# One DMA instead of two for each half of the compression weights, and an earlier load of the constants

## The chip, the cores and the metric

The kernel runs on one core of one Trainium2 chip. TensorE (PE in the profile) multiplies, ScalarE (ACT) and VectorE (DVE) work elementwise, GpSimd (POOL) and SyncE (SP) issue DMAs here. A transfer runs on the DMA engines of the core, of which there are 16. The metric is the device time of one execution in microseconds, lower is better: before the change the median of three runs is 1111.73 us (1110.17 to 1115.11).

## The reference

The input is x (256 tokens by 1024 features, float32) and a conditioning vector c. Three layers follow each other, each a mixer and a feed-forward network, with a norm, a modulation computed from c and a gated residual around each. This is the part of the reference that the change touches, the "compressed" branch of the first mixer:

```
cmp_start = jnp.arange(n_cmp) * NSA_CMP_STRIDE            # 15 windows, stride 16, length 32
gidx = cmp_start[:, None] + jnp.arange(NSA_CMP_LEN)[None, :]
kc = jnp.einsum('bnlgd,lde->bnge', k_cmp[:, gidx] + cmp_pe[:, None, :], cmp_wk)
vc = jnp.einsum('bnlgd,lde->bnge', v_cmp[:, gidx] + cmp_pe[:, None, :], cmp_wv)
```

`cmp_wk` and `cmp_wv` are 32 x 64 x 64 each (512 KB), and both key-value groups g use the same one. `kc` and `vc` (15 x 64 for each group) feed a small softmax for each head, whose result is added to two other attentions of the same heads. The second block's rotary tables and the masks of the second mixer are constants.

## The kernel before

All weights are cut into 273 "units" of 128 x 1024 float32 (512 KB). SP loads unit p into slot `p % 6` of the buffer `raw`; ScalarE rounds it to a high part `wH` (L726), VectorE subtracts to get the low part `wL` (L1082), and TensorE multiplies high and low parts in three passes (L1646 to L1648). SP may load unit p only when the low part of unit p - 6 is done, since that one still reads the slot (semaphores `lo_ready0` to `lo_ready2`, by p modulo 3).

Beside the units there are the "jobs": 512 KB slices of the modulation matrices, loaded into `modbuf` (L578) and accumulated by VectorE (L547, L549). VectorE works through an order written out by hand, so a job that has not landed holds all that stands behind it on VectorE. SP's program too is one list: a wait in it holds every later load.

The first mixer ("ab") starts with the projections of units 0, 1 and 2, then the values of units 3 to 5 (`ab_values`, L1960 to L1966), the gates (a product of 24 rows, whose result VectorE copies out at L1391 and TensorE transposes at L2067), and the projections of units 6 and 7. On VectorE the low parts of units 7 and 8 stand ahead of the copy at L1391. Then follow 15 steps s. Each has scores (L1985, L1988), a minimum and subtraction on VectorE (L1351, L1353), exponentials on ScalarE, transposes (L2000) and products with the values. Step 0 holds `compress("cmpk", 0)` (L1916) and step 1 `compress("cmpv", 1)` (L1919): 128 matmuls each, over 32 positions and 2 groups.

Group 0 sits on partitions 0 to 63 and group 1 on 64 to 127, so the same 64 x 2048 weights are needed twice, in the two halves of `cw`. `cw` is a view of the tile `otok`, by which name the profile calls it. It holds one of the two weight sets at a time. The first is loaded once `h_ready` says that the first norm's output is complete (until then `otok` holds something else), the second once the first compress has ended (`misc_psum`, L632).

GpSimd loads `strips`, 8 DMAs of 256 KB from the bias table, at the same time as SP loads the first `cw`. The constants come in two DMAs: `con[:, 0:CONST_FIRST]` (213 KB) at the start, and `con[:, CONST_FIRST:]` (704 KB) in step 6; TensorE and VectorE wait for the second only after the first feed-forward network (L2137, L1467).

Of the kernel before, what the change touches and what calls it, by code (L numbers as in the profile page):

```python
# [33 lines left out]
HD = 64  # L34
H = 8
G = 2
# [3 lines left out]
NCMP, CLEN, CSTR = 15, 32, 16  # L40
# [27 lines left out]
CONST_FIRST = CONST["blockones"][0]  # L68
# [99 lines left out]
def build_program(nc, A):  # L168
    with ExitStack() as ctx:
        def sb(name, shape, dt=F32):  # L170
            return ctx.enter_context(nc.sbuf_tensor(name, shape, dt))

        def sem(name):
            return ctx.enter_context(nc.semaphore(name))
# [18 lines left out]
        cw = otok[:, :, :].rearrange("p q n -> p (q n)").rearrange("p (l e) -> p l e", e=HD)  # L193
# [10 lines left out]
        con = sb("con", [P, CONST_COLS])  # L204
# [46 lines left out]
        con_landed = sem("con_landed")  # L251
# [11 lines left out]
        cw_landed = sem("cw_landed")  # L263
# [104 lines left out]
        def ab_jobs(s):  # L368
            return min(JOBS_END["ab"], JOBS_END["start"] + (24 * (s + 1) + 13) // 14)
# [140 lines left out]
        def cls(p):  # L510
            return p % 3, p // 3 + 1
# [18 lines left out]
        def bcast(ap, shape):  # L530
            return ap.broadcast_to(shape)
# [24 lines left out]
        def _(sp):  # L556
            def load_unit(p, b=None, i=None):

                if p >= N_UNITS and i is None:
                    return  # L560
                c, n = cls(p)
                slot = p % RING
                if i is None:
                    if p >= RING:
                        sp.wait_ge(lo_ready[c], n - 2)
                    src = A["weights"][p]
                else:
                    sp.wait_ge(lo_ready[c], i * 2 + (n - 2))
                    src = A["weights"][bass.ds(i * RING + p, 1)].rearrange("o p n -> (o p) n")
                sp.dma_start(raw[:, slot, :], src).then_inc(raw_full[slot], 16)  # L570
# [19 lines left out]
            def jobs_upto(n):  # L590
                while Cursor.job < n:
                    load_job(Cursor.job)
                    Cursor.job += 1
# [19 lines left out]
                load_unit(p)  # L613
            sp.dma_start(hot_cmp, A["hot_cmp"]).then_inc(hot_landed, 16)
            sp.dma_start(par[:, PARAM_FIRST:], A["params"][:, PARAM_FIRST:]).then_inc(par_landed, 16)
            for p in range(6, 8):
                load_unit(p)

            sp.wait_ge(h_ready, 4)
            for g in range(G):  # L620
                sp.dma_start(cw[g * HD:(g + 1) * HD], A["cmp_w"][0]).then_inc(cw_landed, 16)
            for p in range(8, 12):
                load_unit(p)
            jobs_upto(JOBS_END["start"] + 2)
            for p in range(12, 14):
                load_unit(p)
            for s in range(AB_STEPS):
                if s == 1:

                    sp.wait_ge(misc_psum, misc["cmpk"] + 1)  # L630
                    for g in range(G):
                        sp.dma_start(cw[g * HD:(g + 1) * HD], A["cmp_w"][1]).then_inc(cw_landed, 16)  # L632
                if s == 6:
                    sp.dma_start(con[:, CONST_FIRST:], A["consts"][:, CONST_FIRST:]).then_inc(con_landed, 16)
                for e in AB_FILL[s]:
                    load_unit(e + RING)
                jobs_upto(ab_jobs(s))
# [999 lines left out]
        def _(pe):  # L1637
# [12 lines left out]
            def misc_free(name):  # L1650
                if misc[name] > 0:
                    pe.wait_ge(misc_taken, misc[name])
# [211 lines left out]
            def mod_products(qs):  # L1864

                for q in qs:
                    _, k, col = START_JOBS[q]
                    pe.wait_ge(start_full[q], 16)
                    for j in range(KT):
                        last = mm(start_bank(col, j), start_slots[q][:, j * P:(j + 1) * P],  # L1870
                                  bcast(cvec[:, 0, k:k + 1], [P, HD]),
                                  start=(j == 0 and q in (2, 9)), stop=False, skip_group_check=True)
                return last
# [30 lines left out]

            def compress(name, n):

                pe.wait_ge(cw_landed, 32 * (n + 1))
                pe.wait_ge(kpe_ready, n + 1)
                misc_free(name)
                win = pt[:, n, :].rearrange("p (l n) -> p l n", n=16)  # L1910
                for l in range(CLEN):
                    for g in range(G):
                        r = slice(g * HD, (g + 1) * HD)
                        w, x_ = cw[r, l, :], win[r, l, 0:NCMP]
                        if n == 0:
                            last = mm(bank[7 - g][r, 0:NCMP], w, x_, start=(l == 0), stop=(l == CLEN - 1),  # L1916
                                      skip_group_check=True)
                        else:
                            last = mm(bank[7 - g][0:NCMP, 0:HD], x_, w, start=(l == 0), stop=(l == CLEN - 1),  # L1919
                                      skip_group_check=True)  # L1920
                last.then_inc(misc_psum, 1)
# [82 lines left out]
            def ab_pv(s):  # L2004

                t, _, _, vcol = ab_heads(s)
                f = t if s < 8 else 4 + t
                first = s >= 8 or s % 2 == 0
                o = ab_o_bank(f)
                pe.wait_ge(pt_ready, 2 * s + 2)  # L2010
                if s == 2:
                    pe.wait_ge(misc_taken, misc["cscore"] + 1)
                if first and f >= 2:
                    pe.wait_ge(fT_ready, f - 1 if f < 4 else f)
                cols = [slice(i * HD, (i + 1) * HD) for i in range(2)]
                for i in range(2):
                    mm(o[cols[i], 0:S], vt[:, 0, vcol, cols[i]], pt[:, i, 0:S], start=first, stop=False,
                       skip_group_check=True)
                for i in range(2):
                    last = mm(o[cols[i], P:S], vt[:, 1, vcol, cols[i]], pt[:, i, S:3 * P], start=False, stop=(s >= 8),  # L2020
                              skip_group_check=True)
                    last.then_inc(pv_done, 1)
# [48 lines left out]
            for s in range(AB_STEPS):  # L2071
# [23 lines left out]
                if s < 2:  # L2095
                    compress("cmpk" if s == 0 else "cmpv", s)
# [152 lines left out]
            for s in range(H + 2):  # L2249
# [13 lines left out]
                if s >= 2:  # L2263
# [3 lines left out]
                    g = h // 4  # L2267
# [134 lines left out]
```

## Time and profile before

| | |
|---|---|
| median of three runs | 1111.73 us (1110.17 to 1115.11) |
| the profiled execution | 1111.73 us, span of its instructions 1109.9 us |
| TensorE busy | 1046.6 us, 94% of the span |
| VectorE busy | 760.0 us, 68% |
| ScalarE busy | 518.7 us, 47% |
| DMA | 229.12 MB, 206 GB/s on average over the span |

The span runs from the first instruction to the last; 1.8 us of the execution's time lie around it. Times in the rows are microseconds from the span's start. TensorE's share says that nearly everything is bound by it on average; the stretch that the change touches is the first tenth, from 30 to 120 us, and there the views by stretch count, not the average.

### The profile page before, as it was taken

How to read it: one execution, taken by the hardware profiler on the slowest of the kernel's cores; microseconds unless marked ns; L12 is line 12 of the kernel's file. 1: busy time of each engine (PE TensorE's matmuls, PEld its weight loads, DVE VectorE, ACT ScalarE, POOL GpSimd, SP SyncE). 2: the span in 40 equal slices, each digit the busy share in tenths (PEclk: the TensorE clock that was granted, in tenths of full speed). 3: DMA queues.
4: the chain of work that ended last, by engine and by line, in shares of the span. 5: the costliest groups of instructions: out<-in, count | busy, mean ns of one | idle time of the engine just before them, and what ended most of it. 6: DMA issues, size and time to landing. Idle time of an engine off the chain costs nothing.

```text
span 1109.9 us, 21157 instructions
## 1 busy us (share of the span) xinstructions
PE 1046.6 (94%) x8292; PEld 1002.1 (90%) x8292; DVE 760.0 (68%) x1161; ACT 518.7 (47%) x906; POOL 4.6 (0%) x14
## 2 busy tenths in 40 slices
PE   6999879999999989999999999998987999999995
PEld 5997669999999979889899999998966999999995
DVE  4757765777777666685577777756764567777784
ACT  2445763544444454464444444445532355555552
POOL 0100000000000000000000000000000000000000
PEclk9989889999999999999999999999965999999998
DMA  9966664488888718504188898754520526555641
GB/s 361 318 203 216 236 229 150 158 303 306 311 295 306 263 46 288 205 1 138 66 307 300 305 304 303 268 206 147 177 95 1 164 74 212 196 170 189 226 173 39
DMA packets 62837, 229.12 MB, mean 206 GB/s; under 512 B 7058, under 2 KB 7314, under 8 KB 62388
## 3 DMA queue, kind: packets, MB, share of 16 engines
q1 hardware_dynamic: 61988, 225.59, 58.8%
q0 software_dynamic: 640, 2.10, 0.8%
q8 instruction: 45, 0.74, 0.3%
q10 hardware_dynamic: 144, 0.52, 0.1%
q14 instruction: 20, 0.16, 0.0%
HBM read 226.62 MB, written 1.57 MB: 206 GB/s over the span
## 4 chain that ended last, share of the span: by engine, by line
PE 81%; DVE 9%; ACT 4%; DMA 2%; issue 2%; SPq 0%; DVEq 0%; ACTq 0%
PE bank L1646 22%; PE bank L1647 22%; PE bank L1648 22%; PE bank L1663 2%; DVE acc L549 2%; PE bank L1672 2%; PE bank L1664 2%; PE bank L2270 1%; DMA x<-in_xT 1%; DVE otok L1136 1%; DMA modbuf<-in_mod_w 1%; PE bank L1734 1%; PE bank L1764 1%; DVE hL L1130 1%; ACT wH L726 1%
## 5 line engine op out<-in xcount | busy, mean ns | idle before, releaser
L1646 PE MATMUL bank<-hH,wH 128*128 128x256 f32 x1576 | 453.1, 287 | 12.2 <-DVE hL L1130 10.9
L1647 PE MATMUL bank<-hL,wH 128*128 128x256 f32 x1576 | 447.6, 284 | 0.0
L1648 PE MATMUL bank<-hH,wL 128*128 128x256 f32 x1576 | 447.5, 284 | 0.0
L1082 DVE TENSOR_TENSOR wL<-raw,wH 128x1024 fp32r<-128x1024 f32 x273 | 326.2, 1222 | 136.9 <-ACT wH L726 136.4
L1646 PEld LDWEIGHTS bank<-hH,wH 128*128 128x128 f32 x1576 | 304.2, 193 | 19.9 <-issue 15.3
L726 ACT ACTIVATE wH<-raw 128x1024 fp32r<-128x1024 f32 x273 | 273.4, 1049 | 79.6 <-PE bank L1648 61.3
L1647 PEld LDWEIGHTS bank<-hL,wH 128*128 128x128 f32 x1576 | 304.3, 193 | 0.2
L1648 PEld LDWEIGHTS bank<-hH,wL 128*128 128x128 f32 x1576 | 304.0, 193 | 0.0
L1646 PE MATMUL bank<-aH,wH 128*128 128x256 f32 x560 | 161.4, 288 | 2.1 <-DVE aL L1263 2.1
L1647 PE MATMUL bank<-aL,wH 128*128 128x256 f32 x560 | 160.6, 287 | 0.0
L1648 PE MATMUL bank<-aH,wL 128*128 128x256 f32 x560 | 160.5, 287 | 0.0
L1646 PEld LDWEIGHTS bank<-aH,wH 128*128 128x128 f32 x560 | 109.8, 196 | 3.1 <-issue 3.1
L1647 PEld LDWEIGHTS bank<-aL,wH 128*128 128x128 f32 x560 | 109.9, 196 | 0.0
L1648 PEld LDWEIGHTS bank<-aH,wL 128*128 128x128 f32 x560 | 109.7, 196 | 0.0
L820 ACT ACTIVATE sn<-bank 128x256 f32<-128x256 f32 x44 | 16.9, 384 | 112.4 <-PE bank L1648 112.4
L835 ACT ACTIVATE aH<-sn 128x256 fp32r<-128x256 f32 x66 | 27.6, 418 | 64.4 <-DVE sn L1261 64.4
L1263 DVE TENSOR_TENSOR aL<-sn,aH 128x256 fp32r<-128x256 f32 x66 | 28.1, 426 | 33.6 <-ACT aH L835 33.6
L549 DVE SCALAR_TENSOR_TENSOR acc<-modbuf,par,acc 128x1024 f32<-128x1024 f32 x30 | 38.4, 1281 | 10.2 <-DMA modbuf<-in_mod_w 9.4
L747 ACT ACTIVATE sq<-x 128x512 f32<-128x512 f32 x28 | 17.5, 629 | 36.2 <-DVE x L1161 15.6
L830 ACT ACTIVATE sn<-pr 128x256 f32<-128x256 f32 x22 | 9.2, 418 | 53.3 <-DVE pr L1255 53.3
L825 ACT ACTIVATE pr<-bank,par 128x256 f32<-128x256 f32 x44 | 22.4, 559 | 19.9 <-PE bank L1648 19.9
L775 ACT ACTIVATE proj<-bank 128x256 f32<-128x256 f32 x35 | 13.3, 381 | 39.2 <-PE bank L1648 39.0
(295 smaller groups left out, 1133.1 us busy)
## 6 DMA issues: line engine op xcount, KB each, us to landing
raw<-in_weights SPq DMA_DIRECT2D x273, 512.0 KB, 4.8
modbuf<-in_mod_w SPq DMA_DIRECT2D x83, 512.0 KB, 5.1
modbuf<-in_w_ada SPq DMA_DIRECT2D x48, 512.0 KB, 5.1
strips<-bias_table POOLq DMA_DIRECT2D x8, 256.0 KB, 6.8
otok<-in_cmp_w SPq DMA_DIRECT2D x4, 512.0 KB, 8.9
raw<-in_mod_w SPq DMA_DIRECT2D x2, 512.0 KB, 4.7
otok<-in_mod_w SPq DMA_DIRECT2D x2, 512.0 KB, 10.1
sn<-in_mod_w SPq DMA_DIRECT2D x2, 512.0 KB, 12.1
```

The lines of the kernel that those rows point to most:

```text
L549: ops.scalar_tensor_tensor(out=dst, in0=src, scalar=cc[:, k:k + 1], in1=dst, op0=ALU.mult, op1=ALU.add).then_inc(mod_used, 1)
L726: nc.scalar.activation(wH[:, slot, :], raw[:, slot, :], ACT.Copy).then_inc(hi_ready[c], 1)
L825: last = nc.scalar.activation(pr[:, t % 2, n * S:(n + 1) * S], bk[:, n * S:(n + 1) * S], ACT.Identity, bias=row[:, 4 * n + 3:4 * n + 4], s ...
L835: nc.scalar.activation(aH[:, t % 2, :], sn[:, t % 2, S:2 * S], ACT.Copy).then_inc(aH_ready, 1)
L1082: V.tensor_tensor(wL[:, slot, :], raw[:, slot, :], wH[:, slot, :].bitcast(F32), ALU.subtract).then_inc(lo_ready[c], 1)
L1263: V.tensor_tensor(aL[:, t % 2, :], sn[:, t % 2, S:2 * S], aH[:, t % 2, :].bitcast(F32), ALU.subtract).then_inc(aL_ready, 1)
L1646: mm(out, lhs_h, rhs_h, start=start, stop=False, skip_group_check=True)
L1647: mm(out, lhs_h, rhs_l, start=False, stop=False, skip_group_check=True)
L1648: return mm(out, lhs_l, rhs_h, start=False, stop=stop, skip_group_check=True)
L1663: mm(bank[6][:, 0:S], ones, buf[:, 0:S], start=(b == 0), stop=False, skip_group_check=True)
L1664: mm(bank[6][:, 0:S], ones, buf[:, S:2 * S], start=False, stop=(b == 3), skip_group_check=True).then_inc(sq_used, 1)
L1672: last = mm(bank[7][:, j:j + P], mod_column(m, j), ones, start=True, stop=True, skip_group_check=True)
```

## The change

Each half of the compression weights comes in one DMA to 128 partitions, whose source names the 64 x 2048 block twice by a leading dimension of size 2 and step 0 (`G` is 2, `HD` 64, `CLEN` 32; `bcast` calls `broadcast_to`). `compress` waits for 16 counts where it waited for 32. The load of unit 7 goes behind the first of these DMAs, the 704 KB of constants go from step 6 to between units 11 and 12, and the first two jobs go behind units 12 and 13.

```diff
             sp.dma_start(par[:, PARAM_FIRST:], A["params"][:, PARAM_FIRST:]).then_inc(par_landed, 16)
-            for p in range(6, 8):
+            load_unit(6)
+
+            sp.wait_ge(h_ready, 4)
+            sp.dma_start(cw, bcast(A["cmp_w"][0].unsqueeze(0), (G, HD, CLEN, HD))).then_inc(cw_landed, 16)
+            for p in range(7, 12):
                 load_unit(p)
-
-            sp.wait_ge(h_ready, 4)
-            for g in range(G):
-                sp.dma_start(cw[g * HD:(g + 1) * HD], A["cmp_w"][0]).then_inc(cw_landed, 16)
-            for p in range(8, 12):
+            sp.dma_start(con[:, CONST_FIRST:], A["consts"][:, CONST_FIRST:]).then_inc(con_landed, 16)
+            for p in range(12, 14):
                 load_unit(p)
             jobs_upto(JOBS_END["start"] + 2)
-            for p in range(12, 14):
-                load_unit(p)
             for s in range(AB_STEPS):
                 if s == 1:
                     sp.wait_ge(misc_psum, misc["cmpk"] + 1)
-                    for g in range(G):
-                        sp.dma_start(cw[g * HD:(g + 1) * HD], A["cmp_w"][1]).then_inc(cw_landed, 16)
-                if s == 6:
-                    sp.dma_start(con[:, CONST_FIRST:], A["consts"][:, CONST_FIRST:]).then_inc(con_landed, 16)
+                    sp.dma_start(cw, bcast(A["cmp_w"][1].unsqueeze(0), (G, HD, CLEN, HD))).then_inc(cw_landed, 16)
...
-                pe.wait_ge(cw_landed, 32 * (n + 1))
+                pe.wait_ge(cw_landed, 16 * (n + 1))
```

On SP, from the load of unit 6 to that of unit 15, this stood in a row before (the `raw` rows are units 6, 7, 8 and so on; `x2` means two equal ones; the names in brackets are the semaphores waited for):

```order
L570 DMA raw<-in_weights 128x1024 [waits lo_ready0]
L570 DMA raw<-in_weights 128x1024 [waits lo_ready1]
L621 DMA otok<-in_cmp_w 64x2048 [waits h_ready]
L621 DMA otok<-in_cmp_w 64x2048
L570 DMA raw<-in_weights 128x1024 [waits lo_ready2]
...
L578 DMA modbuf<-in_mod_w 128x1024 x2
L570 DMA raw<-in_weights 128x1024 [waits lo_ready0]
...
L632 DMA otok<-in_cmp_w 64x2048 [waits misc_psum]
L632 DMA otok<-in_cmp_w 64x2048
```

And after the change the same stretch of SP reads so:

```order
L570 DMA raw<-in_weights 128x1024 [waits lo_ready0]
L619 DMA otok<-in_cmp_w 128x1x2048 [waits h_ready]
L570 DMA raw<-in_weights 128x1024 [waits lo_ready1]
...
L622 DMA con<-in_consts 128x1408
L570 DMA raw<-in_weights 128x1024 [waits lo_ready0]
L570 DMA raw<-in_weights 128x1024 [waits lo_ready1]
L578 DMA modbuf<-in_mod_w 128x1024 x2
L570 DMA raw<-in_weights 128x1024 [waits lo_ready2]
L630 DMA otok<-in_cmp_w 128x1x2048 [waits misc_psum]
```

Units 7 to 14 now all stand behind the first `cw` load, and the jobs behind units 12 and 13. The destination is 128 rows in one piece. The other engines' lists are the same instructions in the same order; TensorE's wait for `cw_landed` alone has another value.

## Rows read from the trace of the kernel before

**Rows 1.** The page: span, busy time of engines, chain of work by engine.

```profile
span 1109.9 us, 21157 instructions
PE 1046.6 (94%) x8292; PEld 1002.1 (90%) x8292; DVE 760.0 (68%) x1161; ACT 518.7 (47%) x906; POOL 4.6 (0%) x14
PE 81%; DVE 9%; ACT 4%; DMA 2%; issue 2%; SPq 0%; DVEq 0%; ACTq 0%
```

**Rows 2.** Stretches: bounds, length, busy time and count by engine, PEclk, DMA share, GB/s.

```profile
20.00:24.00 4.00, 4.00 (x19) 3.43 (x19) 2.36 (x3) 1.33 (x3) 0.00 (x0) 1.00 1.03 419
36.00:40.00 4.00, 4.00 (x38) 4.00 (x36) 0.45 (x2) 0.89 (x3) 0.41 (x1) 1.00 1.03 405
44.00:48.00 4.00, 4.00 (x36) 4.00 (x35) 4.00 (x4) 3.75 (x7) 0.00 (x0) 1.00 1.01 243
60.00:64.00 4.00, 4.00 (x37) 3.66 (x36) 2.17 (x3) 3.75 (x5) 0.00 (x0) 1.00 1.02 404
72.00:76.00 4.00, 4.00 (x97) 3.87 (x97) 3.83 (x7) 2.22 (x9) 0.00 (x0) 1.00 0.02 4
80.00:84.00 4.00, 4.00 (x22) 4.00 (x22) 2.30 (x9) 1.86 (x8) 0.00 (x0) 0.55 1.00 235
115.00:121.00 6.00, 5.87 (x25) 3.54 (x26) 3.31 (x11) 3.06 (x9) 0.00 (x0) 0.50 0.94 352
```

**Rows 3.** SP's timeline: start, duration, line, out<-in, count.

```profile
1.20 0.89 SPq L585 DMA_DIRECT2D raw<-in_mod_w  x2
2.14 0.34 SPq L598 DMA_DIRECT2D strips<-in_rel  x1
2.52 0.35 SPq L599 DMA_DIRECT2D con<-in_consts  x1
2.91 0.43 SPq L585 DMA_DIRECT2D otok<-in_mod_w  x1
43.40 1.20 SPq L621 DMA_DIRECT2D otok<-in_cmp_w  x2
78.05 1.11 SPq L632 DMA_DIRECT2D otok<-in_cmp_w  x2
79.83 0.92 SPq L578 DMA_DIRECT2D modbuf<-in_mod_w  x2
```

**Rows 4.** Single DMAs at 1.7, 2.1, 2.5 and 2.9 us: KB, us to landing.

```profile
raw<-in_mod_w SPq DMA_DIRECT2D x1, 512.0 KB, 5.3
...
strips<-in_rel SPq DMA_DIRECT2D x1, 102.0 KB
con<-in_consts SPq DMA_DIRECT2D x1, 213.0 KB, 7.3
otok<-in_mod_w SPq DMA_DIRECT2D x1, 512.0 KB, 8.2
```

**Rows 5.** Single DMAs at 43.4, 44.0, 78.6 and 91.0 us, the same columns.

```profile
otok<-in_cmp_w SPq DMA_DIRECT2D x1, 512.0 KB, 10.7
otok<-in_cmp_w SPq DMA_DIRECT2D x1, 512.0 KB, 13.7
otok<-in_cmp_w SPq DMA_DIRECT2D x1, 512.0 KB, 7.1
modbuf<-in_mod_w SPq DMA_DIRECT2D x1, 512.0 KB, 3.6
```

**Rows 6.** TensorE's timeline; in brackets idle time before it, and its releaser.

```profile
9.49 3.75 PE L1886 MATMUL bank<-strips 34*128 34x256 f32 x8 [9.49 <-DMA strips<-in_rel]
65.81 0.30 PE L2067 MATMUL bank<-con,sq 24*128 24x24 f32 x2
73.58 4.43 PE L1916 MATMUL bank<-pt,otok 64*64 64x15 f32 x128
85.74 3.75 PE L1919 MATMUL bank<-otok,pt 64*15 64x64 f32 x128 [1.33 <-DMA otok<-in_cmp_w]
90.56 0.60 PE L1988 MATMUL bank<-proj 64*128 64x256 f32 x4
115.13 0.90 PE L2000 MATMUL bank<-con,pr 128*128 128x128 f32 x3 [2.71 <-ACT pt L952]
```

**Rows 7.** Timelines of ScalarE and VectorE, the same columns.

```profile
59.81 1.06 ACT L726 ACTIVATE wH<-raw 128x1024 fp32r<-128x1024 f32 x1 [9.37 <-DMA raw<-in_weights]
...
60.90 1.23 DVE L1082 TENSOR_TENSOR wL<-raw,wH 128x1024 fp32r<-128x1024 f32 x1 [3.88 <-ACT wH L726]
63.06 0.41 DVE L1391 COPY sq<-bank 24x256 f32<-24x256 f32 x1 [0.93 <-PE bank L1648]
89.64 2.67 DVE L549 SCALAR_TENSOR_TENSOR acc<-modbuf,par,acc 128x1024 f32<-128x1024 f32 x2 [7.27 <-DMA modbuf<-in_mod_w]
93.28 0.29 DVE L1351 CUSTOM_DVE_ANT_0 sn<-bank,strips 128x128 f32<-128x128 f32 x1
115.97 1.28 DVE L549 SCALAR_TENSOR_TENSOR acc<-modbuf,par,acc 128x1024 f32<-128x1024 f32 x1 [0.99 <-DMA modbuf<-in_mod_w]
```

## The prediction

> **What bounds the kernel now.** I read the page first: TensorE is busy 94% of the span and 81% of the chain that ended last [rows 1]. Time lost ahead of the feed-forward networks is therefore not won back; they start later by what the first mixer loses. Then the stretches to 121 us, since all moved DMAs but one lie there [rows 2]. The reader is to see three things. Where plain 128-partition loads run alone, the DMA engines move 404 to 419 GB/s. With the strips (44 to 48 us) and with a `cw` load (80 to 84 us) they are as busy but move 243 and 235 GB/s. And from 72 to 76 us they move nothing, because SP waits for the first compress before it may load the second `cw`. So the first `cw` load has slack: issued at 43.40, its second DMA landed 13.7 us after its issue at 44.0, so at 57.7, and it is used at 73.58 [rows 3, 5, 6]. The second has none: issued at 78.05, landed 7.1 us after 78.6, so at 85.7, and TensorE had stood 1.33 us for it. VectorE stood 7.27 us for the job two places behind it, which landed at 89.6 [rows 3, 5, 7].
>
> **Where I look for the cost: one DMA on how many engines?** The source of the new DMA has size 2 outermost, its destination 128. The trace holds one DMA whose outermost count does not divide by 16: `rel`, 34 rows. Issues and landings around it [rows 3, 4]: the 512 KB ahead of it landed at 1.67 + 5.3 = 7.0 us, the 213 KB behind it at 9.8, the next 512 KB at 11.1. `rel` has no landing time in the view (the only one), but TensorE, which waited for it alone, started at 9.49 [rows 6]. So 102 KB took about 2.4 us where 512 KB take 1.3. Sixteen engines at 412 GB/s, the middle of those, give 25.7 GB/s each; 104 thousand bytes in 2.4 us are 43 GB/s, which is close to two engines' share of 51, and 34 has no divisor up to 16 but 1 and 2. The new DMA's counts, 2 and 128, have 2 as their largest common divisor. I take it that it runs on two engines.
>
> The Trainium skill says this outright: DMA: Bandwidth & Descriptors, section "Why a DMA increments its semaphore by 16 and not by 1", has the number of engines chosen as the largest one up to 16 that divides the slowest dimension, other than 1, of both sides, and its "Rules for kernel authors" name a leading zero-stride broadcast as the case that is confined to few engines. The `rel` rows agree with it. The skill's SBUF page, SBUF — State Buffer, section "Door 1: The DMA port swizzle", would speak for the change instead: 64 partitions reach half the ports, and the 235 GB/s of the old `cw` load agree. By that page alone the new load would take its full rate, which is the second rival below.
>
> **The change part by part.**
>
> *First load.* 1,048,576 bytes over two engines of 25.7 GB/s are 20.4 us (ends 20.0 and 24, the latter by `rel`'s 43 GB/s). It is issued at 43.4 as before. The strips' 2.1 MB share the engines with it until about 49 (44 to 48 us at 243 GB/s), so that it starts in earnest between 45 and 51; I take 48. It lands at 68.4, still ahead of 73.58. What is behind it is what counts. Each of units 7 to 11, the constants, units 12 and 13 and the jobs has a sixteenth of its bytes on each of these two engines, and landings follow the order of issue in every row that I read. So unit 7 lands at 69.7 and unit 8 at 71.0 (1.3 us each). Unit 8 landed at 59.8 before [rows 7]. VectorE does the low parts of 7 and 8 ahead of the gates' copy: 71.0 + 1.06 (high part) + 1.23 (low part) + 0.41 (copy) + 0.2 = 73.9, and TensorE's transpose L2067, at 65.81 before, waits for that: 8.1 us. Nothing covers it, as TensorE's next projection stands behind the transpose. Later units come every 1.3 us and the jobs at about 81, which is ahead of the shifted need.
>
> *The clock.* After TensorE had stood 2.7 us at 112 to 115 the granted clock was 0.50, the 1.2 GHz level, for the six microseconds to 121 [rows 2, 6]. At that level 22 matmuls ran in 4 us where 37 do at full clock [rows 2]. A stand of 8 us brings the same: the 24 matmuls of unit 7 take 4.4 us and not 2.6. That is 1.8 us (ends 0 and 3). The first compress ends 9.9 us late, and SP issues the second `cw` at 88.0.
>
> *Second load.* A lone 512 KB job lands after 3.6 us, of which 1.3 are transfer [rows 5], so 2.3 us are fixed. 20.4 + 2.3 = 22.7 us after the issue, where it was 7.65. Unit 15 and job 2 follow at 1.3 each: job 2 lands 25.3 us after the issue, where it was 11.6. That is 13.7 us more, and VectorE has nothing before it that it could do. TensorE starts its 128 matmuls at 22.7. Before, from their start at 85.74 to the end of the scores at 91.16 it was 5.4 us, so at full clock the scores are done at 28.1, while VectorE with two jobs and a weighing reaches L1351 at 25.3 + 3.64 = 28.9 (89.64 to 93.28 before). At the low clock, after 16 us of standing, the 3.75 us become up to 6.3, and TensorE is the later one by 1.8. I take 0.9 of that: 14.6 for the second load.
>
> *What is saved.* One issue of about 0.55 us twice, inside the longer landing. The 704 KB leave step 6: the queue there is shorter by 1.8 us, and VectorE's 0.99 us for a job at 115.97 [rows 7] may go, though the chain runs over TensorE and ScalarE there: 0, with ends 0 and -1. In their new place they stand behind unit 11 and delay unit 12 by 1.8 us; it is used after the shifted projections, so nothing. Moving the two jobs costs nothing for the same reason.
>
> Sum: 8.1 + 1.8 + 13.7 + 0.9 = 24.5 us. The profiled execution was 1111.73 us (span 1109.9 and 1.8 around it), which is also the median of the runs. Forecast 1136.2. Own range: the start of the first load (-3 to +3), the clock at both places (-2.7 to +2.1), the engines' rate (-0.8 to +7.2), -1 for the constants: all at once is unlikely, so 1129 to 1144.
>
> **The rivals.**
>
> *Two engines, but nothing queues behind them* (the later DMAs' sixteenths find their way past). Against it are the landings in order of issue. The first load would then be hidden by its slack, and of the second TensorE's wait alone would remain: landing at 22.7 after 78.05, scores at 28.1, so L1351 at 106 and up to 2.6 later, where it was 93.28. 13 to 15 us: 1126.
>
> *Sixteen engines at full rate* (not slower, the other side). If the destination's 128 alone sets the spread, 1 MB takes 2.6 us and lands 4.9 us after its issue, not 7.65. Job 2 comes 4.9 + 2.6 = 7.5 us after it in place of 11.6, TensorE's 1.33 us go, its scores are done at 89.8 and VectorE reaches L1351 3.4 us sooner; the first load gives back 2.2 us of queue and the constants take 1.8. For it speaks that the old load demonstrably ran at half rate; against it `rel`. It decides if TensorE never stands longer than before at L1919. 1108.3, which is within 0.5%.
>
> *Two engines that get in each other's way.* In the old `cw` load the engines moved 235 GB/s for all their being busy [rows 2], 0.58 of the full rate. Should the two meet the same limit, each load takes 35 us: 24.5 + 2 x 14.8 = 54, so 1166. Against it: `rel`, which ran near its two engines' full share.
>
> **How the numbers follow.** The forecast has 0.78, nothing queueing 0.05, sixteen engines 0.13, two in each other's way 0.04. 1136.2 is the likeliest. The range goes down to the first rival and leaves out the second and the last (0.17) and little of the forecast's own tail: 1126 to 1146. What a measurement of this kernel can tell from no change is about 0.5%, 5.6 us: slower by more than that is 0.86 (the forecast and the two rivals on its side, less 0.01), within it 0.12, faster by more 0.02.
>
> **What would show it.** In the changed kernel the DMA share should stand near 2/16 = 0.13 at some 50 GB/s for 15 us or more, twice: up to 68 us and between about 91 and 110 us. The new `cw` rows should have no landing time, as `rel` has none. TensorE should stand about 8 us ahead of L2067 and about 15 ahead of L1919 (1.33 before), ScalarE some 20 us for unit 7, and PEclk should be 0.50 after both. The first step is wrong if the second load lands within 8 us of its issue; the step on queueing if ScalarE gets unit 8 before 65 us; the sum if the networks behind change their length, which a later stretch of equal work would show.

## The result and the profile after

The changed kernel took 1149.08 us in the median of four executions (1145.94, 1148.99, 1149.17, and one of 2003.06 for which no cause was found) against 1113.42 us of the kernel before, run beside it. The ratio is 1.0305, with a 95% interval of 1.0245 to 1.0365; it is taken from the fast executions alone and leaves out the one of 2003.06. The forecast was 1136.2, its range 1126 to 1146. The loss is 35.6 us (profiled execution 1147.28 against 1111.73), where 24.5 were forecast. The direction held, and so did the two engines and the queue behind them; the forecast put at nothing what the loads queued behind take from the two engines.

The page of the changed kernel, the lines that answer to [rows 1] (the last is the chain that ended last, by engine):

```profile
span 1145.5 us, 21155 instructions
PE 1048.4 (92%) x8292; PEld 1004.1 (88%) x8292; DVE 760.2 (66%) x1161; ACT 518.4 (45%) x906; POOL 4.6 (0%) x14
PE 78%; DVE 8%; DMA 7%; ACT 4%; issue 2%; SPq 0%; DVEq 0%; ACTq 0%
```

The work of the engines is the same to a few us. What has grown is the DMA part of the chain, from 2% to 7%. The chain of waits of the changed kernel, between 39 and 128 us, shows where (start, duration, what). Left out are "issue" rows of 0.02 to 0.04 us and, at the dots, matmuls of 0.1 to 0.5 us, among them scores, and ScalarE's copy of a projection:

```profile
42.82 0.64 SPq L619
43.51 35.27 DMA raw<-in_weights
78.80 1.07 ACT wH L722
79.89 1.23 DVE wL L1078
81.14 1.22 DVE wL L1078
82.36 0.33 DVE sq L1387
82.74 0.41 PE bank L2063 x2
...
92.14 3.86 PE bank L1912 x128
96.00 0.02 issue
96.02 24.68 DMA otok<-in_cmp_w
120.70 0.04 issue
120.75 5.27 PE bank L1915 x128
```

Two DMAs fill 60 of the 78 us from 43 to 121. The first piece is not the compression weights themselves but unit 7, issued right behind them: it needed 35.27 us, and the whole program hung on it. Then come its high part, the low parts of units 7 and 8, the gates' copy and the transpose at 82.74, which stood at 65.81 before [rows 6]. The second piece is the second `cw`, 24.68 us after its issue; before, the second of its two DMAs landed 7.1 us after its own issue [rows 5].

Timelines of the changed kernel, with the idle time ahead and what ended it, answer to [rows 6, 7]:

```profile
78.80 1.06 ACT L722 ACTIVATE wH<-raw 128x1024 fp32r<-128x1024 f32 x1 [31.07 <-DMA raw<-in_weights]
82.74 0.41 PE L2063 MATMUL bank<-con,sq 24*128 24x24 f32 x2 [17.44 <-DVE sq L1387]
120.75 5.27 PE L1915 MATMUL bank<-otok,pt 64*15 64x64 f32 x128 [19.39 <-DMA otok<-in_cmp_w]
123.22 2.67 DVE L549 SCALAR_TENSOR_TENSOR acc<-modbuf,par,acc 128x1024 f32<-128x1024 f32 x2 [23.58 <-DMA modbuf<-in_mod_w]
127.71 0.29 DVE L1347 CUSTOM_DVE_ANT_0 sn<-bank,strips 128x128 f32<-128x128 f32 x1 [0.88 <-PE bank L1984]
```

The last row is the subtraction of step 2's scores, at 93.28 before [rows 7]. I use it as the mark of how far the first mixer has come: 34.4 us late, nearly all of the 35.6. That the two are so close is in part chance. The low part that starts at 465.11 us in the kernel before starts 33.9 us later here, and the one at 524.19 us before starts 36.6 us later: 2.7 us are lost in between, where the granted clock was 0.83 here (499 to 519 us) and 1.00 before. The last experiments come back to this stretch; 1.2 us of it are made up further on.

The same kernel by stretches (columns as in [rows 2]):

```profile
54.00:56.00 2.00, 2.00 (x14) 2.00 (x13) 1.30 (x2) 0.00 (x0) 0.00 (x0) 1.00 0.25 84
66.00:68.00 2.00, 0.00 (x0) 0.00 (x0) 0.00 (x0) 0.00 (x0) 0.00 (x0) 1.00 0.95 303
72.00:78.00 6.00, 0.00 (x0) 0.00 (x0) 0.00 (x0) 0.00 (x0) 0.00 (x0) 0.50 0.12 51
84.00:86.00 2.00, 2.00 (x11) 2.00 (x11) 1.93 (x5) 1.08 (x3) 0.00 (x0) 0.50 1.02 413
98.00:100.00 2.00, 2.00 (x12) 2.00 (x11) 1.57 (x5) 1.43 (x7) 0.00 (x0) 0.50 0.95 338
106.00:120.00 14.00, 0.00 (x0) 0.00 (x0) 0.00 (x0) 0.00 (x0) 0.00 (x0) 0.50 0.13 52
```

From 106 to 120 us no engine computes, the DMA engines are busy at 0.13, two sixteenths, and move 52 GB/s: 26 each, the share of one engine at full rate. So the load runs on two engines. The rows at 66 and 98 us show something else that the forecast had not counted: while the two work on `cw`, the other fourteen take the DMAs queued behind (all sixteen together move 303 to 338 GB/s), finish their parts of them, and stand.

### The profile page after: what moved, and what is told of

It reads as the page before. It is cut to its first block, busy times and chain, and to the rows that moved or that the text cites. A ratio compares the mean times of both kernels' runs of the same rounds, so it can differ in the third digit from the quotient of the medians.

```text
span 1145.5 us, 21155 instructions
## 1 busy us (share of the span) xinstructions
PE 1048.4 (92%) x8292; PEld 1004.1 (88%) x8292; DVE 760.2 (66%) x1161; ACT 518.4 (45%) x906; POOL 4.6 (0%) x14
## 4 chain that ended last, share of the span: by engine, by line
PE 78%; DVE 8%; DMA 7%; ACT 4%; issue 2%; SPq 0%; DVEq 0%; ACTq 0%
PE bank L1642 21%; PE bank L1644 21%; PE bank L1643 21%; DMA raw<-in_weights 3%; DMA otok<-in_cmp_w 2%; PE bank L1659 2%; PE bank L1668 2%; PE bank L1660 2%; DVE acc L549 2%; PE bank L2266 1%; DMA x<-in_xT 1%; DVE otok L1132 1%; PE bank L1730 1%; DVE wL L1078 1%; PE bank L1760 1%
## 5 line engine op out<-in xcount | busy, mean ns | idle before, releaser
L816 ACT ACTIVATE sn<-bank 128x256 f32<-128x256 f32 x44 | 16.9, 384 | 112.4 <-PE bank L1644 112.4
L743 ACT ACTIVATE sq<-x 128x512 f32<-128x512 f32 x28 | 17.5, 630 | 36.3 <-DVE x L1157 15.6
L1760 PE MATMUL bank<-con 128*128 128x128 f32 x248 | 30.4, 276 | 0.0
```

Source lines behind the costliest of these rows:

```text
L1760: mm(bk[:, 384:512], ident, ones, start=True, stop=True, skip_group_check=True)
```

## The experiments

All edits are against the changed kernel unless it is said otherwise. Medians are set beside those of the kernel before, run on the same chip.

### The shape or the order?

**Rows of 128.** The array in device memory holds the block twice, and the DMA is a plain copy of 128 rows. The host writes the array before the launch.

```diff
-            sp.dma_start(cw, bcast(A["cmp_w"][0].unsqueeze(0), (G, HD, CLEN, HD))).then_inc(cw_landed, 16)
+            sp.dma_start(cw, A["cmp_w"][0]).then_inc(cw_landed, 16)
```

> The changed kernel, but the input array holds the 64 x 2048 block twice, so that source and destination of each cw load are both 128 rows. Same bytes to the core, same order. Theory (the load runs on as many engines as divide both outermost counts, here 16): the second load lands 4.9 us after its issue, TensorE does not stand ahead of the second compress, 1108 to 1110 us. Rival (the moved loads are what costs, or the size of one DMA): it stays above 1130.

Measured: 1110.70 us against 1112.47, ratio 0.998 (0.9952 to 1.0009), a little above the 1108 to 1110 expected and far below the rival's 1130. The same bytes to the same place, after the same order of issues: the loss is gone. The row of its second `cw` DMA (KB, us to landing):

```profile
otok<-in_cmp_w SPq DMA_DIRECT2D x1, 1024.0 KB, 4.8
```

**The new loads in the old order of DMAs** (the kernel before, with only the two broadcast loads put in):

```diff
-                    for g in range(G):
-                        sp.dma_start(cw[g * HD:(g + 1) * HD], A["cmp_w"][1]).then_inc(cw_landed, 16)
+                    sp.dma_start(cw, bcast(A["cmp_w"][1].unsqueeze(0), (G, HD, CLEN, HD))).then_inc(cw_landed, 16)
```

> The kernel before with nothing changed but the two broadcast loads; unit 7, the constants and the jobs stay where they were. Theory: unit 8 still stands behind the first load, so nearly the whole loss is there, 1142 to 1148 us, with DMA share 0.12 for 15 us or more after each load. Rival (moving unit 7 and the 704 KB behind the load is a main part of the loss): under 1130.

Measured: 1148.41 us, ratio 1.0332 (1.0306 to 1.0358), at the upper end of what was expected. Its TensorE timeline at the transpose:

```profile
82.76 0.40 PE L2065 MATMUL bank<-con,sq 24*128 24x24 f32 x2 [17.83 <-DVE sq L1389]
```

**The new order of DMAs with the old loads** (each `cw` again by two DMAs of 64 rows, wait for 32):

```diff
-                pe.wait_ge(cw_landed, 16 * (n + 1))
+                pe.wait_ge(cw_landed, 32 * (n + 1))
```

> The changed kernel with its new order of loads, but with two 64-partition DMAs for each half as before. Theory: the order alone costs nothing, 1110 to 1114 us. Rival (order): 1120 or more.

Measured: 1112.80 us, ratio 0.9997 (0.9969 to 1.0026). VectorE's timeline has the old wait for the job, 7.30 us, and the old mark within 0.3 us [rows 7]:

```profile
89.39 2.67 DVE L549 SCALAR_TENSOR_TENSOR acc<-modbuf,par,acc 128x1024 f32<-128x1024 f32 x2 [7.30 <-DMA modbuf<-in_mod_w]
...
93.03 0.29 DVE L1349 CUSTOM_DVE_ANT_0 sn<-bank,strips 128x128 f32<-128x128 f32 x1
```

Together the three say that the whole loss is the broadcast shape. Moving the constants, unit 7 and the jobs is worth nothing that these runs can measure, which is to about 0.3%, or 3 us.

### How long is the load itself?

The new load has no landing time in the view, as the prediction said of `rel`. So the next kernel makes it visible: SP waits for the landing before it issues anything else.

```diff
             sp.dma_start(cw, bcast(A["cmp_w"][0].unsqueeze(0), (G, HD, CLEN, HD))).then_inc(cw_landed, 16)
+            sp.wait_ge(cw_landed, 16)
...
+                    sp.wait_ge(cw_landed, 32)
```

> The changed kernel, with SP waiting for each cw load to land before it issues anything behind it, so the other 14 engines have nothing to do meanwhile. The loads took about 28 and 24 us where two free engines would need 20.4 + 2.3. Theory (loads running beside them on the other engines slow the two down): the second load lands 22 to 23 us after its issue, the first about 70 us from the start, TensorE's gates' transpose comes at 77 and not at 82.7, 1141 to 1146 us in all. Rival (two engines are this slow by themselves): the first load still ends at 77 and the whole comes out 3 to 5 us above the changed kernel, over 1150.

Measured: 1145.00 us, ratio 1.0304 (1.0277 to 1.0331). SP's timeline, the issues of `cw` and the first that follows each:

```profile
44.53 0.65 SPq L619 DMA_DIRECT2D otok<-in_cmp_w  x1
73.14 2.34 SPq L570 DMA_DIRECT2D raw<-in_weights  x5
...
94.55 0.54 SPq L631 DMA_DIRECT2D otok<-in_cmp_w  x1
116.65 0.33 SPq L570 DMA_DIRECT2D raw<-in_weights  x1
```

And two stretches of it:

```profile
54.00:72.00 18.00, 13.01 (x92) 12.47 (x91) 3.01 (x4) 0.00 (x0) 0.00 (x0) 1.00 0.13 52
98.00:114.00 16.00, 0.43 (x4) 0.22 (x2) 0.14 (x1) 0.38 (x1) 0.00 (x0) 0.65 0.13 53
```

Alone, the second load needs 22.1 us, within 0.6 of the forecast's 22.7. The first, with only GpSimd's strips beside it, needs 28.6 (27.9 in the next kernel, where nothing differs up to there; 28.3 in the mean), so the strips cost it about 6.2 us. In the changed kernel it needed 34.7 (worked out below, from unit 7's landing). The transpose comes at 80.57 and not at the expected 77, in part because `cw` was issued 1.7 us later here than in the changed kernel (44.53 against 42.82); counted from that issue it comes 3.9 us sooner than there. Holding back everything else for 28.6 and 22.1 us does not make the kernel slower than the changed one, so what stands behind the load gains nothing from being issued early.

The trace holds every DMA packet with its duration, and shows the slowing directly. Each `cw` load is 128 packets of 8 KB, nearly always two of them at a time. In the held kernel, from 98 to 114 us, nearly every one took 309 ns, which is 26.5 GB/s. In the changed kernel, between 56 and 72 us, when weights and constants landed beside them, they took 412 to 470 ns in the mean of each 4 us, and 311 ns from 72 us on, when the fourteen stood. The second load's took 402 to 455 ns until 108 us and 311 after.

**Is it the core's memory or the device memory that the others contend for?** To the held kernel, four DMAs of 512 KB from device memory to device memory are added, issued right behind the second load, before SP waits:

```diff
+                    for n in range(4):
+                        sp.dma_start(A["scratch"][n], A["weights"][20 + n]).then_inc(scratch_done, 16)
                     sp.wait_ge(cw_landed, 32)
```

> As the kernel that holds SP until each cw load has landed, but four DMAs of 512 KB from HBM to an unused place in HBM are issued right behind the second load. The second load took 22.1 us with nothing beside it and about 24.3 with 2 MB of loads to the core's memory beside it. If those disturb it by writing to the same part of the core's memory, it takes 22 us here; if they disturb it in reading from HBM or in what the engines share, 24 us or more.

Measured: 1148.35 us in one run. SP's timeline again:

```profile
91.78 0.54 SPq L632 DMA_DIRECT2D otok<-in_cmp_w  x1
92.36 2.57 SPq L634 DMA_DIRECT2D scratch<-in_weights  x4
114.34 0.33 SPq L571 DMA_DIRECT2D raw<-in_weights  x1
```

22.6 us, 0.5 more than alone. The other engines were busy with it (94 to 96 us: share 0.99, 385 GB/s in the stretches), so neither their being busy nor traffic in device memory slows the two by more than that. Nor do the parts that stand behind on the two engines themselves get ahead: 2 MB more would have a sixteenth, 131 KB, on each, 5 us at 25.7 GB/s. In the changed kernel four DMAs of 512 KB stood behind the second load too (units and jobs), and it needed 24.7 us. What differs there is that they write to the core's memory, as `cw` does. That is where I put the contention; it is an inference from these two kernels, as no run wrote to chosen partitions only.

**Four copies instead of two.** In the held kernel the outermost size becomes 4, for both loads. The kernel then has the first 32 rows of each weight set four times and leaves out the other 32, so its output is not the reference's; the bytes and the destination are the same:

```diff
+                    sp.dma_start(cw, bcast(A["cmp_w"][1][0:32].unsqueeze(0), (4, 32, CLEN, HD))).then_inc(cw_landed, 16)
+                    sp.wait_ge(cw_landed, 32)
```

> As the holding kernel, but the source is the first 32 rows of each weight set, named four times (outermost size 4 in place of 2). The data are other ones, the bytes and the destination the same. Theory (as many engines as divide both outermost counts): four engines, and the second load lands 2.3 + 10.2 = 12 to 13 us after its issue, DMA share 0.25 meanwhile. Rival (any repeated source takes the same slow way): 22 us and 0.13 as with two.

Measured: 1133.52 us in one run. SP's timeline and one stretch of the second load:

```profile
85.13 0.56 SPq L631 DMA_DIRECT2D otok<-in_cmp_w  x1
102.87 0.33 SPq L570 DMA_DIRECT2D raw<-in_weights  x1
```

```profile
90.00:100.00 10.00, 0.00 (x0) 0.00 (x0) 0.00 (x0) 0.00 (x0) 0.00 (x0) 0.66 0.25 72
```

The share is now 0.25, four engines: their number follows the outermost size, here and at 2. But the load takes 17.7 us where 12 to 13 were expected. With the 2.3 us fixed taken off, 1,048,576 bytes in 15.4 us are 68 GB/s, 17 for each engine and not 25.7. That is a mean: between 90 and 100 us half of the packets took 420 ns or more and one in twenty 619 or more, twice the 309 of the undisturbed ones. So four engines do get in each other's way, and two don't. The Trainium skill has a reason, SBUF — State Buffer, section "Door 1: The DMA port swizzle (why `[64,N]` ≈ `[32,N]`)": each of partitions 0 to 31 shares its port with the one 32 above it, and so does each of 64 to 95. With shares of 32 partitions two engines that keep step would write to the same ports; with shares of 64 each has its own half. By that rule each would fall to half, an estimate of 12.8 GB/s; the run gave 17, so it agrees in direction, and the old `cw` load, 235 GB/s into 64 partitions with all engines busy [rows 2], agrees too. No run here shows which ports were used, and none rules out that four engines which read the same block of device memory disturb each other there.

### How much is each of the two loads?

**Broadcast for the first only, and for the second only.** The other load is two DMAs of 64 rows again. TensorE's wait in the first of the two kernels (in the second it is `32 + 16 * n`):

```diff
-                pe.wait_ge(cw_landed, 16 * (n + 1))
+                pe.wait_ge(cw_landed, 16 + 32 * n)
```

> The changed kernel with the second half loaded by two 64-partition DMAs again. Theory: what the first load costs, 18 us at the end of the first compress, stays until the end, and the second behaves as before: 1128 to 1132 us.

> The changed kernel with the first half loaded by two 64-partition DMAs again. Theory: TensorE stands some 15 us ahead of the second compress and nothing else changes: 1127 to 1131 us. With the previous kernel this should add up to the changed kernel's 35 us; if the two were to share a cause further back they would add up to more or to less.

Measured: 1132.26 us (ratio 1.0175, 1.0143 to 1.0208) with the first, just above what was expected, and 1130.16 (1.0171, 1.0144 to 1.0198) with the second. The mark in VectorE's timeline, of the first kernel and then of the second:

```profile
110.78 0.29 DVE L1348 CUSTOM_DVE_ANT_0 sn<-bank,strips 128x128 f32<-128x128 f32 x1
```

```profile
109.98 0.29 DVE L1348 CUSTOM_DVE_ANT_0 sn<-bank,strips 128x128 f32<-128x128 f32 x1 [0.73 <-PE bank L1985]
```

17.5 and 16.7 us late: together 34.2, against 34.4 with both. The two losses add up at the mark (the ratios' excesses, 0.0346 in sum against 0.0305, agree within their intervals), so neither load's delay covers the other's.

### Is the load at full width worth anything?

In the kernel with rows of 128 the mark stands at 88.93 us, 4.35 earlier than before, yet its time is that of before. Of the 4.35, 1.1 are there when the second load is issued (76.97 against 78.05), and 3.3 are gained behind it. Four runs ask where the 4 us go: the 128-row loads in the old order of DMAs, and then second profiles of the kernel before and of both 128-row kernels.

```diff
-            for g in range(G):
-                sp.dma_start(cw[g * HD:(g + 1) * HD], A["cmp_w"][0]).then_inc(cw_landed, 16)
+            sp.dma_start(cw, A["cmp_w"][0]).then_inc(cw_landed, 16)
```

> The kernel before in its old order of loads, with nothing changed but that the input array holds the block twice and each cw load is one DMA of 128 rows. Theory: the second load lands 4.9 us after its issue and VectorE reaches the scores of step 2 3 to 4 us earlier; of that 1 to 4 us reach the end: 1108 to 1111 where before is 1112. Rival (the order of the loads was the source of the 4 us gained at 89 us in the changed order): no gain at 89 us.

Measured, in 12 executions: 1111.96 us against 1112.27, ratio 1.0001 (0.9981 to 1.002). The expected gain of 1 to 4 us did not show. Its profiled execution was the fastest seen, 1105.72 us, and the other eleven lay between 1107.64 and 1116.75. The mark is early in the old order too, so the lead comes from the load and not from the order:

```profile
89.42 0.29 DVE L1349 CUSTOM_DVE_ANT_0 sn<-bank,strips 128x128 f32<-128x128 f32 x1
```

For the second profiles only a comment is added to the code:

```diff
+# second look
```

> The kernel before, profiled a second time. In the 128-row kernels the scores of step 2 come 4 us earlier than in the one profile of before, and yet their times are the same within 0.2%. If stretches at the 1.2 GHz level that fall at random times take the gain back, this profile has the scores of step 2 at 93 us again, and a span that differs from 1109.9 by a few us through such stretches alone, likely between 410 and 480 us. If something systematic takes it back, this profile is the same as the first within 1 us throughout.

> The 128-row kernel in the old order, profiled a second time (its first profile has a span of 1103.9 us, low among its runs). Random clock: scores of step 2 at 89 us again, the end anywhere between 1103 and 1113 us by the sum of its stretches at 1.2 GHz. Systematic: the lead of 4 us is lost at one and the same place in this and in the next kernel.

> The 128-row kernel in the new order, profiled a second time (in its first profile the lead of 4 us was lost at 476 to 480 us beside 13.7 us at 1.2 GHz, where the profile of before has none). Random clock: the lead is lost elsewhere or not at all. Systematic: again at 476 us.

Measured, one run each: 1114.06 us (before), 1108.26 (rows of 128, old order), 1110.21 (rows of 128, new order). The same stretch in the second profile of the kernel before and then in that of rows of 128 in the new order (PEclk is the third number from the end):

```profile
465.00:485.00 20.00, 18.49 (x86) 15.46 (x86) 11.81 (x32) 9.09 (x24) 0.00 (x0) 0.66 0.08 26
```

```profile
465.00:485.00 20.00, 20.00 (x103) 17.68 (x104) 13.40 (x41) 10.11 (x28) 0.00 (x0) 0.67 0.01 1
```

In the first profile of before the granted clock was 1.00 there, with 132 matmuls where these have 86 and 103. Two low parts of the same units, on either side of this stretch, tell what that costs. In the kernel before they start at 465.11 and 524.19 us in its first profile and at 463.07 and 527.82 in its second, so one and the same program needs 5.7 us more between them in one execution than in another. In the four profiles of 128-row kernels the granted clock was 1.00 and 0.83 (old order, first and second profile) and 0.66 and 0.67 (new order); against the first profile of before they lost 0.0, 2.7, 5.8 and 5.6 us there. So the place is always the same, and what is lost at it follows the clock: none at 1.00, 2.7 us at 0.83, near 5.7 at 0.66. What decides the clock there is not shown; it is not the change, as the kernel before has both ends.

The mark of the kernel before stood at 92.63 us in its second profile, against which the four are 2.9 to 3.7 us early. The low part ahead of the stretch still comes early in all four, by 4.1 to 7.0 us against the first profile of before and by 2.1 to 4.9 against the second. One profile of each kernel can't tell such a gain from what the clock does near 470 us. The 12 executions can: their interval allows a gain of at most 0.2%, 2 us. Where the rest of the lead goes stays open.

## Why the prediction was wrong

**What bounds the kernel, and how many engines.** Right. TensorE waited where it was said to, what was lost in the first mixer was not won back (34.4 us late at the mark, 33.9 at 465 us, 35.6 at the end), and the share of 0.12 to 0.13 at 51 to 53 GB/s says two engines. The inference from `rel`, one DMA of 102 KB, carried it. The view of the changed kernel shows no landing for the new loads either.

**The failed step: the length of the first load.** The forecast had it land at 68.4, 25.0 us after its issue: 4.6 lost to the strips and 20.4 at full rate. In the changed kernel unit 7 landed at 78.8; with 1.3 us for its own part the load itself landed at about 77.5, 34.7 us after its issue at 42.82. The trace's packets agree: the last of `cw` ended at 77.08, and in the held kernel SP went on 0.46 us after the last one. Of the 9.7 us missing, 3.3 are there in the two kernels where SP holds back the rest (28.3 in the mean): alone the load takes 22.1 and not 20.4, since the fixed part, 2.3 us, was counted for the second load and forgotten for the first, and the strips cost 6.2, not 4.6. The other 6.4 (34.7 less 28.3) are the loads queued behind, on the other fourteen engines, which stretched the packets of `cw` from 309 ns to over 400. The prediction took two engines at their full share for untouchable by the rest: in its sum this term stood at nothing, without a reason. The third rival, 1166, had held engines that get in each other's way to be possible and gave it 0.04; it looked at the two among themselves, where there was none, and not at the fourteen. The transpose was thus 16.9 us late (82.74 against 65.81), where 8.1 were forecast.

**The queue behind.** Right: when the first of the two engines had done its last packet of `cw`, at 76.08, its next was a 4 KB packet, the size of a unit's; unit 7 landed at 78.8, the low parts of 7 and 8 stood ahead of the gates' copy, and the kernel that issues nothing meanwhile is no slower. The first rival (nothing queues, 1126) falls with it. Its other half, that the old slack would hide the first load, falls as well: the load at 77.5 would have been late for the first compress at 73.58 [rows 6].

**The clock.** Right in kind, 0.7 us too much. It fell during the stand (72 to 78 us at 0.50) and was still 0.50 from 84 to 86; the first compress ended 18.0 us late, 1.1 more than the transpose (1.8 forecast). The low clock itself was sized well: from the transpose to the start of the compress it took 9.4 us and 7.8 before, 1.6 more. The compress then ran 0.6 us shorter than before (3.86 against 4.43), at clock 1.00 (92 to 96 us) where the kernel before had 0.84 (74 to 78 us); the forecast had taken it as of the same length.

**The second load.** 24.7 us to its use (22.7 forecast, 22.1 alone): four loads of 512 KB stood behind it, on the fourteen, and stretched its packets too. Job 2 was there 27.2 us after the issue (25.3 forecast). The mark came 31.7 us after the issue where it was 15.2 before: 16.5 for this term, 14.6 forecast. TensorE was the later one there by 0.88 us; the forecast's 0.9 was the middle between 0 and 1.8, so that it fits so well is luck.

**The moved DMAs.** Right at nothing, by the kernel with the new order alone.

The sum in the prediction's own terms: 24.5, and 8.8 for the first load, -0.7 for the clock, 1.9 for the second load make 34.5; the mark has 34.4. The corrections are differences of the same rows, so that the sum comes out shows only that none was left out.

**Sixteen engines** (1108.3): excluded for the new load, but the kernel with rows of 128 is what that rival described. Its load landed after 4.8 us (4.9 in the rival), its mark came 4.35 us sooner (3.4 in the rival, and 3.3 counted from the issue), and the time moved less than could be measured.

**The range.** It gave the engines' rate -0.8 to +7.2 us for the two loads together, from `rel` alone, and called all ends together unlikely. Even all upper ends together, 12.3 us, give 1148.5, less than the median. A queue of 2.5 MB and more beside the load was in the text as something that waits, never as something that slows.

## What to carry to other kernels

When a DMA's outermost size is small (2 and 4 were tried here), count the engines it leaves and divide the bytes by their rate; then add what they lose to the others' writes, and all that is issued behind it on that queue. To need a block in two halves of the partitions, keep it twice in device memory and load 128 rows at once, or use two DMAs. A transfer with slack is not free to slow down if a queue stands behind it: the slack counts from the first waiter in the queue, here unit 7, and not from the load's own use.

## What was not expected of the hardware

- Two DMA engines that write 128 partitions alone keep 26 GB/s each (309 ns for a packet of 8 KB); with the strips beside them 1 MB takes 28.3 us in place of 22.1, with the strips and further weight loads about 34.7 (packets of 412 to 470 ns), but with traffic between places of device memory only 22.6.
- Four engines with shares of 32 partitions reached 17 GB/s each.
- The granted clock from 465 to 485 us varies between executions of the same program, 1.00 or 0.66 of full, and moves its time by 5.7 us, more than a 4 us gain in the first mixer.
